# Eight load buffers for the gate panels, modulation sums one step ahead, small weights loaded in the first stage

**Profile.** The page is one execution under the profiler, slowest core; times in us unless marked ns, Lnnn a source line. Parts: engine busy times, 40 slices in busy tenths (PEclk is TensorE's granted clock), DMA queues, the critical chain, the costliest instruction groups (busy, mean ns, idle before and its releaser), DMA issues. The chain is left out here.

```text
span 421.8 us, 5200 instructions; the slowest of 8 cores (415.0 to 421.8 us)
## 1 busy us (share of the span) xinstructions
PE 365.0 (87%) x1870; PEld 308.2 (73%) x1870; DVE 304.9 (72%) x444; ACT 250.9 (59%) x370; POOL 36.2 (9%) x46
## 2 busy tenths in 40 slices
PE   0484999999999998868597899989959999999993
PEld 0373888899999996546475789867847888787882
DVE  1299899295988899846464531438979999998984
ACT  3557553346724536747756961516856988887772
POOL 0178000000110000000002330000000000000000
PEclk9997999999999999998886999999986999999998
DMA  8988899904599998898500002929985999999941
GB/s 213 322 294 251 271 271 320 331 33 149 153 287 324 331 313 260 230 271 241 159 2 0 0 2 87 312 58 229 359 303 186 288 334 330 342 323 321 331 188 50
DMA packets 26572, 95.64 MB, mean 227 GB/s; under 512 B 2801, under 2 KB 2801, under 8 KB 26546
## 3 DMA queue, kind: packets, MB, share of 16 engines
q1 hardware_dynamic: 26546, 95.31, 71.8%
HBM read 94.77 MB, written 0.52 MB: 226 GB/s over the span
## 5 line engine op out<-in xcount | busy, mean ns | idle before, releaser
L165 ACT ACTIVATE whi<-raw 128x1024 fp32r<-128x1024 f32 (+2 forms) x65 | 66.9, 1039 | 50.6 <-DMA raw<-in_panels 28.5
L172 DVE TENSOR_TENSOR wlo<-raw,whi 128x1024 fp32r<-128x1024 f32 (+2 forms) x65 | 77.0, 1200 | 17.2 <-ACT whi L165 16.9
L172 DVE TENSOR_TENSOR wlo<-xraw,whi 128x1024 fp32r<-128x1024 f32 x54 | 65.0, 1222 | 7.6 <-ACT whi L165 6.8
L187 PE MATMUL ps<-whi,uhi 128*128 128x296 f32 (+3 forms) x176 | 60.6, 344 | 7.9 <-DVE wlo L172 7.9
L165 ACT ACTIVATE whi<-xraw 128x1024 fp32r<-128x1024 f32 x54 | 56.5, 1059 | 13.9 <-PE ps L189 13.6
L188 PE MATMUL ps<-wlo,uhi 128*128 128x296 f32 (+3 forms) x176 | 59.4, 338 | 0.0
L189 PE MATMUL ps<-whi,ulo 128*128 128x296 f32 (+3 forms) x176 | 59.3, 337 | 0.0
L187 PEld LDWEIGHTS ps<-whi,uhi 128*128 128x128 f32 x176 | 33.5, 190 | 14.0 <-DVE wlo L172 10.7
L187 PE MATMUL ps<-uhi,whi 128*128 128x512 f32 (+1 forms) x96 | 35.3, 367 | 6.6 <-DVE ulo L498 6.6
L249 DVE SCALAR_TENSOR_TENSOR ada_raw<-ada_raw,csil 128x1024 f32<-128x1024 f32 x32 | 38.7, 1248 | 1.3 <-DMA ada_raw<-in_w_ada 1.3
L187 PE MATMUL ps<-whi,u2hi 128*128 128x512 f32 x88 | 37.1, 422 | 1.0 <-DVE u2lo L1289 1.0
(11 more groups left out here) (260 smaller groups left out, 683.4 us busy)
## 6 DMA issues: line engine op xcount, KB each, us to landing
raw<-in_panels SPq DMA_DIRECT2D x58, 512.0 KB, 7.7
xraw<-in_panels SPq DMA_DIRECT2D x54, 512.0 KB, 9.7
ada_raw<-in_w_ada SPq DMA_DIRECT2D x16, 1024.0 KB, 9.6
gsig<-in_w_ada SPq DMA_DIRECT2D x8, 1024.0 KB, 9.6
arena<-in_x SPq DMA_DIRECT2D x4, 1024.0 KB, 13.7
raw<-in_panels SPq DMA_DIRECT2D x4, 384.0 KB, 10.5
raw<-in_panels SPq DMA_DIRECT2D x3, 444.0 KB, 12.1
wuq<-in_w_uq SPq DMA_DIRECT2D x1, 768.0 KB
```

The source lines that it names most:

```text
L165: act.activation(m.whi[:, n % SLOTS, 0:width(n)], raw(m, n), ACT.Copy).then_inc(m.w_hi, 1)
L172: dve.tensor_tensor(m.wlo[:, n % SLOTS, 0:width(n)], raw(m, n), m.whi[:, n % SLOTS, 0:width(n)], ALU.subtract).then_inc(m.w_lo, 1)
L187: pe.matmul(out, lhs[0], rhs[0], start=start, stop=False)
```

**Old kernel.**

| what | value |
|---|---|
| time, median of 3 runs | 422.64 us (419.92 to 425.32) |
| profiled execution, its own time | 423.58 us |
| span of its slowest core | 421.8 us (the eight: 415.0 to 421.8) |
| PE, DVE, ACT busy | 365.0, 304.9, 250.9 us (87, 72, 59%) |
| DMA | 95.64 MB, mean 227 GB/s |
| mean granted TensorE clock, slowest core | 0.956 |
| ACT on a panel of `raw` (L165) | 1039 ns, 65 times, idle 50.6 us before, 28.5 of it for DMA |
| DVE on a panel of `raw` (L172) | 1200 ns, 65 times |
| DVE on half of a modulation piece (L249) | 1248 ns |

**Reference program.**

```python
ada = jax.nn.silu(c) @ w_ada[l] + b_ada[l]                 # 1024 -> 6 * 1024
sh1, sc1, gt1, sh2, sc2, gt2 = [a[:, None, :] for a in jnp.split(ada, 6, axis=-1)]

u = rmsnorm(h, g_mix[l]) * (1.0 + sc1) + sh1
z = u @ w_in[l]
(qm, km, vm, om, ipre, fpre, q_lat, kv_lat, kr_raw, gate_m, gate_a) = split_cols(z, IN_SIZES)
...                                  # convolution of qm, km; chunkwise mLSTM; head norm
hm = (jax.nn.sigmoid(om.astype(f32)) * hm.reshape(B, S, M_WIDTH)).astype(x.dtype)
y_m = hm @ w_branch_m[l]
...                                  # latent attention: w_uq, w_ukv, rotary part, softmax
y_a = oa @ w_branch_a[l]
y = jax.nn.sigmoid(gate_m) * y_m + jax.nn.sigmoid(gate_a) * y_a
h = h + gt1 * (y @ w_out[l])
u2 = rmsnorm(h, g_ffn[l]) * (1.0 + sc2) + sh2
g_, up = (u2 @ w_ffn_in[l])[..., :D_FF], (u2 @ w_ffn_in[l])[..., D_FF:]
h = h + gt2 * ((jax.nn.silu(g_) * up) @ w_ffn_out[l])
```

**Modification.** The output-gate and branch-gate panels pass through eight buffers: the four of `raw` and four more that lie over `ada_raw`. The two first loads into each half of `ada_raw` wait until VectorE has taken its last modulation piece. The numbering of the buffers is computed from one function. Pieces of the modulation weights are loaded, and summed, one position or more ahead of where they were. The small weights move from the mix stage into permanent room and are loaded behind the first value panel. The scratch for dynamic DMA is set to 1024.

```diff
--- before.py
+++ after.py
@@ -50,13 +50,13 @@
 NPANEL = P_FO + FT
 
 LVW, LVK, VW = LW + MD, 3, (MH - 1) * MD
-RAW, XRAW, SLOTS = 4, 8, 4
+RAW, GRAW, XRAW, SLOTS = 4, 4, 8, 4
 
 
 NADA, FIRST, ADA_SLOTS = 24, KT, 3
 
-ADA_BEFORE = {P_V + 1: (11,), P_V + 3: (12,), P_QM: (13,), P_QM + 1: (14,), P_QM + 2: (15, 16), P_QM + 3: (17,),
-              P_QL: (18, 19), P_OM: (20, 21), P_OM + 1: (22, 23)}
+ADA_BEFORE = {P_V + 1: (11,), P_V + 3: (12,), P_QM: (13, 14, 15), P_QM + 1: (16,), P_QM + 2: (17,), P_QM + 3: (18,),
+              P_QL: (19, 20), P_OM: (21, 22), P_OM + 1: (23,)}
 
 
 COLS = {}
@@ -137,24 +137,28 @@
     return LVK * LVW if P_LV <= n < P_V else 2 * VW if P_V <= n < P_QM else PW
 
 
+def slot_of(n):
+
+    if n < P_OM:
+        return (n - P_OM) % RAW
+    return (n - P_OM) % (RAW + GRAW) if n < P_BM else (n - P_BM) % (RAW + XRAW)
+
+
 def raw_slot(n):
 
-    if n < P_BM:
-        return (n - P_BM) % RAW, n // RAW
-    n -= P_BM
-    slot = n % (RAW + XRAW)
-    return slot, n // (RAW + XRAW) + ((P_BM + slot) // RAW if slot < RAW else 0)
+    slot = slot_of(n)
+    return slot, sum(slot_of(p) == slot for p in range(n))
 
 
 def raw(m, n):
-    slot = raw_slot(n)[0]
-    return (m.raw[:, slot, 0:width(n)] if slot < RAW else m.xraw[:, slot - RAW, 0:width(n)])
+    slot = slot_of(n)
+    return m.raw[:, slot, 0:width(n)] if slot < RAW else (m.graw if n < P_BM else m.xraw)[:, slot - RAW, 0:width(n)]
 
 
 def load_panel(sp, m, n):
-    last = n - RAW if n < P_BM + RAW else n - RAW - XRAW
-    if last >= (0 if n < P_BM + RAW else P_BM):
-        sp.wait_ge(m.w_lo, last + 1)
+    before = [p for p in range(n) if slot_of(p) == slot_of(n) and (slot_of(n) < RAW or (p < P_BM) == (n < P_BM))]
+    if before:
+        sp.wait_ge(m.w_lo, before[-1] + 1)
     sp.dma_start(raw(m, n), m.io.panels[n, :, 0:width(n)]).then_inc(m.raw_landed[raw_slot(n)[0]], 16)
 
 
@@ -203,6 +207,7 @@
         conv = alloc("conv", [P, 2, CONV + S])
         temp = conv[:, :, CONV:CONV + S]
         ada_raw = alloc("ada_raw", [P, ADA_SLOTS - 1, 2, D])
+        m.graw = ada_raw[:, :, :, :].rearrange("p a s k -> p (a s) k")
         csil = alloc("csil", [P, D])
         aff = alloc("aff", [P, 2 * KT])
         pos_i = alloc("pos_i", [P, NC], I32)
@@ -270,7 +275,14 @@
             for p in range(P_V, P_BM + RAW):
                 for n in ADA_BEFORE.get(p, ()):
                     ada_load(sp, n)
+                if p in (P_G, P_G + 2):
+                    sp.wait_ge(ada_done, NADA - 2 + (p - P_G) // 2)
                 load_panel(sp, m, p)
+                if p == P_V:
+                    sp.dma_start(m.wuq[:, :, :], io.w_uq.rearrange("(k p) n -> p k n", p=P)).then_inc(m.small_landed, 16)
+                    sp.dma_start(m.wukt, io.w_ukt).then_inc(m.small_landed, 16)
+                    sp.dma_start(m.wuv[:, :, :], io.w_uv).then_inc(m.small_landed, 16)
+                    sp.dma_start(m.kmask, io.kmask).then_inc(m.small_landed, 16)
 
         @block.gpsimd
         def _(pool):
@@ -538,24 +550,25 @@
             low(P_LV, 2)
             ada_pair(dve, 9)
             low(P_LV + 2, 1)
+            ada_pair(dve, 10)
             keys_in(0)
             keys_in(1)
             keys_conv(0)
             keys_conv(1)
-            ada_pair(dve, 10)
             keys_in(2)
+            ada_pair(dve, 11)
             keys_in(3)
+            ada_pair(dve, 12)
             low(P_V, 1)
             keys_conv(2)
-            ada_pair(dve, 11)
+            ada_pair(dve, 13)
             low(P_V + 1, 1)
             keys_conv(3)
-            ada_pair(dve, 12)
-            ada_pair(dve, 13)
+            ada_pair(dve, 14)
             low(P_V + 2, 1)
-            ada_pair(dve, 14)
+            ada_pair(dve, 15)
             low(P_V + 3, 1)
-            ada_pair(dve, 15)
+            ada_pair(dve, 16)
 
             dve.wait_ge(lat_drained, NC)
             dve.wait_ge(rows_landed, 16)
@@ -563,7 +576,7 @@
             dve.tensor_tensor(gx[:, :, :], m.lat[:, :, LF:LF + MH], bias(0), ALU.add).then_inc(g_ready, 1)
             step(dve.tensor_tensor(m.ig[:, :, :], m.lat[:, :, LI:LI + MH], bias(1), ALU.add))
             step(dve.tensor_tensor(m.ig[:, :, :], m.ig[:, :, :], bc(m.const[:, K_GMASK:K_GMASK + NC], MH), ALU.add))
-            ada_pair(dve, 16)
+            ada_pair(dve, 17)
             low(P_QM, 2)
             dve.wait_ge(g_soft, 1)
             step(dve.tensor_scalar(gx[:, :, :], gx[:, :, :], 0.0, None, ALU.min))
@@ -572,8 +585,8 @@
             step(dve.tensor_scalar(m.tailsum[:, OWN - 1, :], m.lf[:, OWN - 1, :], 0.0, None, ALU.mult))
             for t in range(OWN - 2, -1, -1):
                 step(dve.tensor_tensor(m.tailsum[:, t, :], m.tailsum[:, t + 1, :], m.lf[:, t + 1, :], ALU.add))
-            ada_pair(dve, 17)
             ada_pair(dve, 18)
+            ada_pair(dve, 19)
             low(P_QM + 2, 1)
 
             dve.wait_ge(lat_rms, 1)
@@ -589,15 +602,13 @@
             step(dve.tensor_tensor(rot[:, 3, :, :], x1, sin, ALU.mult))
             dve.tensor_tensor(m.kr[:, :, 0:ROPE // 2], rot[:, 0, :, :], rot[:, 1, :, :], ALU.subtract)
             dve.tensor_tensor(m.kr[:, :, ROPE // 2:ROPE], rot[:, 2, :, :], rot[:, 3, :, :], ALU.add)
-            ada_pair(dve, 19)
             ada_pair(dve, 20)
+            ada_pair(dve, 21)
             low(P_QM + 3, 1)
-            ada_pair(dve, 21)
+            ada_pair(dve, 22)
             low(P_QL, 2)
-            ada_pair(dve, 22)
-            low(P_OM, 1)
             ada_pair(dve, 23)
-            low(P_OM + 1, 3)
+            low(P_OM, 4)
 
             dve.wait_ge(m.w_used, P_QM + 4)
             qin = kn(conv[:, 1, 0:MH * HALO], MH)
@@ -731,8 +742,7 @@
     with ExitStack() as ctx:
         alloc = lambda name, shape, dt=F32: ctx.enter_context(nc.sbuf_tensor(name, shape, dt))
         sem = lambda name: nc.alloc_semaphore(name)
-        wuq = alloc("wuq", [P, QR // P, AH * AQK])
-        wukt, wuv = alloc("wukt", [NOPE, AH, P]), alloc("wuv", [P, AH, AV])
+        wuq, wukt, wuv = m.wuq, m.wukt, m.wuv
         ckvt, ckvt_lo, cqt = alloc("ckvt", [P, S], F32R), alloc("ckvt_lo", [P, S], F32R), alloc("cqt", [P, QR // P, P])
 
 
@@ -757,7 +767,6 @@
         den, ri, ss, var, sc = (alloc(n, [P, MH]) for n in ("den", "ri", "ss", "var", "sc"))
         num = alloc("num", [P, MH, VA])
 
-        w_landed = sem("w_landed")
         ckvt_split, krt_split, qr_split, qabs_split, mask_ready = (sem(n) for n in ("ckvt_split", "krt_split", "qr_split", "qabs_split", "mask_ready"))
         suf_done, a_ready, rows_done, r_ready, rb_done = sem("suf_done"), sem("a_ready"), sem("rows_done"), sem("r_ready"), sem("rb_done")
         ckvt_done, ckvt_ready, krt_done, krt_ready, cqt_done, cqt_ready = (sem(n) for n in ("ckvt_done", "ckvt_ready", "krt_done", "krt_ready", "cqt_done", "cqt_ready"))
@@ -772,10 +781,6 @@
 
         @block.sync
         def _(sp):
-            sp.dma_start(wuq[:, :, :], io.w_uq.rearrange("(k p) n -> p k n", p=P)).then_inc(w_landed, 16)
-            sp.dma_start(wukt[:, :, :], io.w_ukt).then_inc(w_landed, 16)
-            sp.dma_start(wuv[:, :, :], io.w_uv).then_inc(w_landed, 16)
-            sp.dma_start(prob[ONE:ONE + 1, 0, :], io.kmask).then_inc(w_landed, 16)
             for n in range(P_BM + RAW, P_BM + RAW + XRAW):
                 if n == P_BM + RAW:
                     sp.wait_ge(num_done, 1)
@@ -903,8 +908,8 @@
             dve.sem_inc(a_ready, 1)
             dve.wait_ge(krt_ready, 2)
             dve.tensor_tensor(krt[KL:KL + ROPE, :], m.ps[0:ROPE, 3 * BANK:5 * BANK], krt[KH:KH + ROPE, :], ALU.subtract).then_inc(krt_split, 1)
-            dve.wait_ge(w_landed, 64)
-            dve.tensor_copy(krt[ONE:ONE + 1, :], prob[ONE:ONE + 1, 0, :]).then_inc(mask_ready, 1)
+            dve.wait_ge(m.small_landed, 64)
+            dve.tensor_copy(krt[ONE:ONE + 1, :], m.kmask).then_inc(mask_ready, 1)
             split_lo(dve, m, P_BM)
             split_lo(dve, m, P_BM + 1)
             dve.wait_ge(rows_done, 1)
@@ -1007,7 +1012,7 @@
 
             scores_t(0)
             scores_t(1)
-            pe.wait_ge(w_landed, 64)
+            pe.wait_ge(m.small_landed, 64)
             pe.wait_ge(ckvt_split, 2)
             pe.wait_ge(cqt_ready, 1)
             for half in range(2):
@@ -1446,6 +1451,9 @@
             m.cs, m.ig, m.lf = tmp("cs", [P, 2, NC * ROPE // 2]), tmp("ig", [P, NC, MH]), tmp("lf", [P, NC, MH])
             m.tailsum, m.qlat = tmp("tailsum", [P, OWN, MH]), tmp("qlat", [P, QR])
             m.sq, m.rows = tmp("sq", [P, 2, QR]), tmp("rows", [P, NROWS])
+            m.wuq, m.wuv, up = tmp("wuq", [P, QR // P, AH * AQK]), tmp("wuv", [P, AH, AV]), tmp("wukt", [P, AH * P])
+            m.wukt, m.kmask = kn(up[0:NOPE, :], AH), up[3 * ROPE:3 * ROPE + 1, :]
+            m.small_landed = nc.alloc_semaphore("small_landed")
             stage_project(nc, m, io)
             m.xraw = ctx.enter_context(nc.sbuf_tensor("xraw", [P, XRAW, PW], F32, side="right"))
             stage_mix(nc, m, io)
```

(2 more changed lines are left out.)

**Estimate beforehand.** The prediction took the 20 output and gate panels to be bound by their arrival through four load buffers. Gains of 9 us there and 3 us at the middle stage, together 12 us, gave 410.5 us, between 404 and 418 us.

**Outcome.** The kernel now needs 3.1% less time.

| | before | after |
|---|---|---|
| time, median of 4 runs each | 421.45 us | 409.08 us |
| ratio, 95% interval | | 0.969 (0.962 to 0.977) |
| profiled execution, its own time | 423.58 us | 409.88 us |
| span of its slowest core | 421.8 us | 408.1 us |
| median span of the cores of each die | 417.6, 417.1 us | 404.4, 403.8 us |

The change takes 12.4 us, 3.1%. The slices of the page after, beside those of before: TensorE's slices 16 to 20 were 8 8 6 8 5 and are now 9 8 8 8 9, and DMA slice 9, nearly empty before (33 GB/s), is full (329 GB/s).

What follows compares the result with a forecast made beforehand.

Steps and rivals of the forecast that it cites:

- the gate panels are bound by their arrival: 161 to 198 us: TensorE waits on arrival of the 20 output and gate panels, 1.9 us each against 1.4 us of matmuls.
- the later panels come 10 us early since 3.3 MB are moved ahead of them: Output and gate panels: moving 1.3 MB small weights and 2 MB modulation loads earlier gives some 10 us, six panels of lead.
- eight buffers raise the rate because more loads are in flight, to 1.6 us for a panel: Output and gate panel loads: more in flight brings the rate from 272 nearer 320 GB/s, 1.6 instead of 1.9 us a panel.
- TensorE's 28 us then bound the 20 panels, with VectorE beneath, barely: The 20 panels: TensorE's own 28 us becomes the bound, 9 us less; VectorE (24 us plus query convolution) and ScalarE fit beneath.
- the small loads' wait of 4.4 us gives 3 us: Start of the middle stage: TensorE's 4.4 us wait goes, ScalarE's and VectorE's first work gives some back, leaving 3 us.
- the delayed low parts of the value panels cost nothing: Value panels: low parts come behind one more 2.6 us sum, with nothing on the path because TensorE has backlog.
- all stages behind shift with it: Stages behind the panels and middle-stage start: bound by themselves, so they move earlier by the same gain.
- 9 + 3 = 12 us: Whole kernel: 9 us from the 20 panels plus 3 us from the small loads' wait, together 12 us.

**Why the prediction was right, and which of its steps were not.**

Forecast were 410.5 us, between 404 and 418, and faster by over 2%; measured were 409.08 us against 421.45, a ratio of 0.969 (0.962 to 0.977). **The main cause is the ring of more than four load buffers for the 20 output-gate and branch-gate panels; the early small weights are the second.** With the ring back at four buffers the kernel took 415.0 us, with the small weights back at the start of the middle stage 414.2 us, and with the modulation sums and their loads back in their old places 409.05 us, as fast as with the whole change. With only the small weights early it took 416.3 us.

- **That the gate panels are bound by their arrival** was right for most of them. Between 160 and 190 us TensorE of one core was busy 22.2 us before and 26.7 after, at full granted clock in both, and its wait for VectorE's low parts fell with ScalarE's wait for panels. The last ten panels, which took TensorE 2.0 us each before, take 1.4 us (medians of the eight cores): that is 5.8 of the 7.8 us. The second, third and fourth branch-gate panel took 2.2, 2.2 and 2.5 us before and take the same after; those are not bound by arrival.
- **That the later panels come 10 us early since 3.3 MB are moved ahead of them** was the step that failed. 1.3 MB of it, the small weights, were never in front of a gate panel: they were issued behind the last one. With only them loaded late again the panels took 30.8 us, against 31.2. The other 2 MB, modulation pieces, did stand ahead. Putting the sums and their loads back made the second to the fourth gate panel land 6.0, 3.2 and 2.4 us later, cost 1.1 us in the panels (32.3 us) and about 1.9 us in the span of the median core, and nothing in the time, which is that of the slowest core.
- **That eight buffers raise the rate because more loads are in flight, to 1.6 us for a panel** came out in the changed kernel: 5.1 loads were in flight on the mean from 162 to 182 us where there had been 2.6, and the last twelve panels landed 1.58 us apart where it had been 2.07. What this step did not see is why four buffers did not give four loads: a buffer was held 8.0 us, 5.4 for the load and 2.6 until ScalarE and VectorE had split it, so one panel per 2.0 us. Nor were eight needed. With eight buffers but at most four loads in flight (3.9 on the mean) the kernel kept the whole gain (ratio 0.970), and so it did with six buffers (3.8 on the mean, ratio 0.969), although in both the last twelve panels landed 1.7 us apart. TensorE took these twelve at 1.5 us each from panels in store, and the store is of the time before, when VectorE held TensorE to 2.2 us and more while the loads went on. How much of the gain is the rate and how much the store no run separates; from four buffers to six, with the rest of the change in place, the landings of the last twelve panels drew together by 3.6 us and TensorE's work on them by 4.3 us. The Trainium skill ("DMA: Bandwidth & Descriptors", the section "Rules for kernel authors") puts the greatest bandwidth at loads of at least 1 MiB; here the panels stayed at 512 KB and the rate from 160 to 190 us rose from 254 to 310 GB/s on one core by the ring alone, so size was not what held it down.
- **That TensorE's 28 us then bound the 20 panels, with VectorE beneath, barely** was too good by 3 us: 31.2 us, 7.8 us less than the 39.0 of before (which I had read as 37). The term that was mis-sized is VectorE's. Its 20 low parts at 1.22 us and the query convolution of 5.4 us (0.9, 1.1 and three times 1.13) are together 29.8 us, more than TensorE's 28. After the change VectorE of core 5 works like this at the third and fourth branch-gate panel, a part of the convolution before each low part, and TensorE waits for the low parts:

```profile
164.61 1.13 DVE L626 SCALAR_TENSOR_TENSOR qt<-conv,cols,qt 128x128 f32<-128x128 f32 x4
165.66 1.22 DVE L176 TENSOR_TENSOR wlo<-ada_raw,whi 128x1024 fp32r<-128x1024 f32 x1
166.80 1.14 DVE L626 SCALAR_TENSOR_TENSOR qt<-conv,cols,qt 128x128 f32<-128x128 f32 x4
167.85 1.22 DVE L176 TENSOR_TENSOR wlo<-ada_raw,whi 128x1024 fp32r<-128x1024 f32 x1
```

```profile
166.94 0.51 PE L191 MATMUL ps<-whi,uhi 128*128 128x512 f32 x1 [0.53 <-DVE wlo L176]
...
169.12 0.50 PE L191 MATMUL ps<-whi,uhi 128*128 128x512 f32 x1 [0.51 <-DVE wlo L176]
```

  All four of its waits for low parts between 160 and 200 us, 2.3 us in total, lie at the second to the fifth branch-gate panel, each behind a part of the convolution. By the trace it is thus the query convolution on VectorE that still holds the panels up; no run moves it.
- **That the small loads' wait of 4.4 us gives 3 us** was too low. From the first matmul of the middle stage to the last query product 3.8 us went, and without the early loads the changed kernel was 5 us slower. The wait was not all: the eight matmuls behind it ran at a lower granted clock as well. On one core the slowest took 1009 ns before (clock 0.52 from 209 to 214 us) and 1006 ns with the small weights late again; with the whole change all eight took 486 to 488 ns at full clock.
- **That the delayed low parts of the value panels cost nothing** was right: the first query product starts at 144.4 us before and 143.7 after, and TensorE is busy all of 80 to 150 us on every core in both. **That all stages behind shift with it** was right too: 12.9 us gained at the first score maximum, 13.2 us at the last residual sum.
- The terms were 9 + 3 = 12 us and the measured ones 7.8 + 3.8, with 0.7 us that is there at the first product, before anything that was forecast: 12.3 us, where the time fell by 12.4. Two errors of about 1 us against each other make the total look better than the steps were.

The smaller scratch for dynamic DMA and the permanent room of the small weights were not taken back alone. The ring, with the sums in their old places (416.3 to 409.05 us), and the small weights (414.2 to 409.1) add up to 12.4 us, the whole of the change, which leaves them nothing of size.

**What to carry to other kernels.**

Where a ring of load buffers is split or converted in place, count a buffer's round: from issue to landing plus all that reads the buffer afterwards, divided by the number of buffers. If that is more than the consumer's time for one tile, more buffers help. The round grows with them, though: it was 8.0 us with four buffers, 10.1 with six and 12.8 with eight. So the sum with the old round promises too much, and a run must say where to stop; here six did what eight did. Add up every engine's work for the stretch before calling one the bound: VectorE's 29.8 us stood above TensorE's 28. Before counting bytes as moved out of the way, look at what was queued behind them; loads behind the last panel cost only the wait for themselves, and the slower matmuls after it, when the next stage needs them at once.

**What the runs showed of the hardware.**

A core's 16 DMA engines can be shown busy for 0.87 of a stretch and move only 250 GB/s, while the same stretch with more buffers shows 0.94 and 310 GB/s: the busy share is not the share of the rate that could be had. The best ten microseconds of panel loads after the change (170 to 180 us) had 335 GB/s as the mean of the eight cores, all loading at once; the Trainium skill ("HBM Reference", "Specifications (TRN2)") gives about 358 GB/s per core as the share when both cores of a pair stream, and the trace stays a little under that. The time from issue to landing of 512 KB grew with the ring, from 5.9 us (median, four buffers) to 8.1 us (eight, all in flight) on the same core, while the rate rose from 250 to 310 GB/s and the kernel became faster: a longer landing time in a deeper ring is no loss by itself.
